# Moving the first expert's gather, loads and low parts into the routing stage

**Trace summary.** One profiled execution on the slowest core, in us unless ns is written; L12 is line 12 of the kernel. 1 busy time (PEld: TensorE's weight loads), 2 busy tenths in 40 slices (PEclk: granted clock), 3 DMA queues, 4 the chain that ended last, 5 costly groups with the idle time before them and its releaser, 6 DMA issues. The chain is left out here.

```text
span 1898.6 us, 37282 instructions
## 1 busy us (share of the span) xinstructions
PE 1635.4 (86%) x15058; PEld 1277.9 (67%) x15058; DVE 1292.4 (68%) x1743; ACT 855.2 (45%) x1358; POOL 383.0 (20%) x353
## 2 busy tenths in 40 slices
PE   6879899999478889688889699659999999999990
PEld 3647676788357777456656488448888888888870
DVE  6447342044668787679885555678898898898854
ACT  5341302132122323243434554337878787787750
POOL 0002122200213333223333000001121112221203
PEclk8989999999568999899999899869999999999995
DMA  9539599713878999999999624069999999999947
GB/s 339 186 112 359 220 347 375 292 50 127 303 263 336 383 352 419 384 344 365 379 369 382 247 89 157 28 240 358 400 410 410 403 410 405 410 409 406 407 183 285
DMA packets 108656, 585.89 MB, mean 309 GB/s; under 512 B 14673, under 2 KB 20081, under 8 KB 55537
## 3 DMA queue, kind: packets, MB, share of 16 engines
q0 software_dynamic: 46608, 304.43, 42.0%
q1 hardware_dynamic: 61920, 279.59, 37.5%
HBM read 538.00 MB, written 45.97 MB: 308 GB/s over the span
## 5 line engine op out<-in xcount | busy, mean ns | idle before, releaser
L2309 DVE TENSOR_TENSOR e_l<-first_w,first_h 128x1024 fp32r<-128x1024 f32 x256 | 294.7, 1218 | 9.7 <-ACT first_h L2306 7.4
L2306 ACT CAST first_h<-first_w 128x1024 fp32r<-128x1024 f32 x248 | 242.9, 1053 | 43.0 <-DMA first_w<-in_w_gate 28.2
L2268 PE MATMUL ps<-first_h,e_xh 128*128 128x512 f32 x512 | 205.4, 401 | 3.6 <-DVE e_xl L2318 3.6
L2269 PE MATMUL ps<-e_l,e_xh 128*128 128x512 f32 x512 | 203.0, 396 | 0.0
L2270 PE MATMUL ps<-first_h,e_xl 128*128 128x512 f32 x512 | 200.9, 392 | 0.0
L644 PE MATMUL ps<-wh,xh 128*128 128x512 f32 (+1 forms) x432 | 183.8, 426 | 6.2 <-DVE wl L879 6.2
L2387 POOL COPY e_row<-order 128x1 uint32 x32 | 81.0, 2530 | 513.8 <-PE ps L2276 417.3
L645 PE MATMUL ps<-wl,xh 128*128 128x512 f32 (+1 forms) x432 | 174.8, 405 | 0.0
L646 PE MATMUL ps<-wh,xl 128*128 128x512 f32 (+1 forms) x432 | 174.6, 404 | 0.0
L2315 DVE TENSOR_TENSOR e_l<-e_w,e_h 128x1024 fp32r<-128x1024 f32 x128 | 148.2, 1220 | 8.1 <-ACT e_h L2312 8.1
L387 DVE STREAM_TRANSPOSE first_w<-first_w 128x2048 f32<-128x2048 f32 x53 | 121.4, 2298 | 6.5 <-DMA first_w<-in_cache_k,rows 6.3
(11 more groups left out here) (363 smaller groups left out, 3203.6 us busy)
## 6 DMA issues: line engine op xcount, KB each, us to landing
e_w<-in_w_down SPq DMA_DIRECT2D x32, 2048.0 KB, 9.0
first_w<-in_w_up SPq DMA_DIRECT2D x62, 1024.0 KB, 7.9
first_w<-in_w_gate SPq DMA_DIRECT2D x62, 1024.0 KB, 10.9
cat<-in_w_in SPq DMA_DIRECT2D x8, 2048.0 KB, 13.0
ys_d<-e_y SPq DMA_DIRECT2D x32, 512.0 KB, 10.1
ys_d<-cat POOLq DMA_DIRECT2D x1, 8192.0 KB, 32.6
kT<-in_x_prompt SPq DMA_DIRECT2D x8, 512.0 KB, 8.2
first_w<-in_w_out SPq DMA_DIRECT2D x4, 1024.0 KB, 10.5
```

What stands on the lines that cost most here:

```text
L2268: pe.matmul(out, high, w_high, start=first, stop=False)
L2269: pe.matmul(out, high, w_low, start=False, stop=False)
L2306: return act.copy(h13[:, :, kk, :], w13[:, :, kk, :])
L2309: return dve.tensor_tensor(l13[:, :, kk, :], w13[:, :, kk, :], h13[:, :, kk, :].bitcast(F32), ALU.subtract)
```

**Starting point.**

| what | before |
|---|---|
| median of 3 runs | 1904.25 us |
| lowest and highest run | 1897.68 and 1907.9 us |
| span of the profiled execution | 1898.6 us |
| mean granted TensorE clock | 0.923 |
| TensorE (PE) busy | 1635.4 us, 86% |
| VectorE (DVE) busy | 1292.4 us, 68% |
| ScalarE (ACT) busy | 855.2 us, 45% |
| GpSimd (POOL) busy | 383.0 us, 20% |
| transfers | 585.89 MB, mean 309 GB/s |

**Computes.**

```python
def hier_moe(x, w_rg, b_rg, w_re, b_re, w1, w3, w2):
    ...
    lg = (xf @ w_rg + b_rg).astype(jnp.float32)
    g = jnp.argmax(lg, axis=-1)
    ...
    top_v, top_i = lax.top_k(le_g, TOP_K)
    gates = g_gate * jax.nn.softmax(top_v, axis=-1)
    eidx = g[:, None].astype(jnp.int32) * EXPERTS_PER_GROUP + top_i.astype(jnp.int32)
    return grouped_experts(xf, eidx, gates, w1, w3, w2).reshape(B, T, D).astype(x.dtype)
    # grouped_experts, for each block of 128 rows of one expert:
    #     h = jax.nn.silu(xblk @ w1[ei]) * (xblk @ w3[ei])
    #     return h @ w2[ei]
```

**Change tried.** The tiles of the first expert (w2, x, row numbers, low parts) and their semaphores are allocated ahead of the routing block, and parts of the experts' first round move into that block. SyncE loads the first w2 at its start, and the first half of the second expert's w13 when four low parts are made. GpSimd makes six of the eight low parts of the first w13, each when its high part is there, then waits for `order`, copies its first column and issues the gather. VectorE keeps the last two low parts, in the experts' block as before.

```diff
@@ -2135,7 +2135,17 @@
                 logits(TILES - 1)
                 k.chosen = choosing.chain.n
         merging.close()
-        k.first_h13 = k.held.enter_context(nc.sbuf_tensor("first_h13", [P, 2, KD, DE], F32R, side="right"))
+        def held(name, shape, dt=F32):
+            return k.held.enter_context(nc.sbuf_tensor(name, shape, dt, side="right"))
+
+        k.first_h13 = held("first_h13", [P, 2, KD, DE], F32R)
+        k.first_w2, k.first_x, k.first_row = held("first_w2", [P, DE // P, D]), held("first_x", [P, D]), held("first_row", [P, 1], U32)
+        s_row = sem("q_row")
+        k.first_l13 = held("first_l13", [P, 2, KD, DE], F32R)
+        q_high = sem("q_high")
+        k.s_w2, k.s_x = nc.alloc_semaphore("e_w2_"), nc.alloc_semaphore("e_x_")
+        k.s_w13 = [nc.alloc_semaphore("e_w13_0"), nc.alloc_semaphore("e_w13_1")]
+        q_low = sem("q_low")
 
         ext, ei = sb("r_ext", [E, P]), sb("r_ei", [E, P], I32)
         starts = sb("r_starts", [P, 2 * E])
@@ -2145,10 +2155,31 @@
         spare_f, spare_e = sb("r_spare_f", [1, SPARE, E]), sb("r_spare_e", [1, SPARE])
         whose = sb("r_whose", [P, 2, T, E + SPARE], F32R)
         gsum = sb("r_gsum", [P, 2, T])
+        q_order = sem("q_order")
         q_cnt, q_extra, q_start, q_whose, q_ot = sem("q_cnt"), sem("q_extra"), sem("q_start"), sem("q_whose"), sem("q_ot")
         COUNT, START, SUM = 1, 2, 3
 
         with nc.Block() as block:
+            @block.sync
+            def _(sp):
+                sp.dma_start(k.first_w2[:], io["w_down"][0, 0].rearrange("(p j) n -> p j n", p=P)).then_inc(k.s_w2, 16)
+                part = slice(0, KD // 2)
+                sp.wait_ge(q_low, KD // 2)
+                for t, name in ((k.first_w13[:, 0, part], "w_up"), (k.first_w13[:, 1, part], "w_gate")):
+                    sp.dma_start(t, io[name][0, 1].rearrange("(p k) f -> p k f", p=P)[:, part]).then_inc(k.s_w13[0], 16)
+
+            @block.gpsimd
+            def _(pool):
+                for kk in range(KD - 2):
+                    pool.wait_ge(q_high, kk + 1)
+                    pool.tensor_tensor(k.first_l13[:, :, kk, :], k.first_w13[:, :, kk, :], k.first_h13[:, :, kk, :].bitcast(F32),
+                                       ALU.subtract).then_inc(q_low, 1)
+                pool.wait_ge(q_order, 1)
+                pool.tensor_copy(k.first_row[:], k.order[:, 0:1]).then_inc(s_row, 1)
+                pool.wait_ge(s_row, 1)
+                pool.indirect_dma_start(out=k.first_x[:], out_offset=None, in_=k.xn,
+                                        in_offset=bass.IndirectOffsetOnAxis(ap=k.first_row[:], axis=0)).then_inc(k.s_x, 16)
+
             @block.vector
             def _(dve):
                 choosing = Choosing(k, dve, q_ch, lg, t4, t32, u32, le, one, both, prefix, best, e_of, rank, over, shift, ci, mine, hot)
@@ -2186,7 +2217,7 @@
                 chain.link(dve.tensor_scalar(spare_e[:], spare_e[:], float(E - 1), None, ALU.min))
                 dve.tensor_copy(k.spare_of[:], spare_e[:])
                 dve.wait_ge(q_ot, 1)
-                dve.tensor_copy(k.order[:], k.ps[:, SUM, 0:E + SPARE])
+                dve.tensor_copy(k.order[:], k.ps[:, SUM, 0:E + SPARE]).then_inc(q_order, 1)
                 dve.wait_ge(q_ex, 2)
                 chain.link(dve.reduce_sum(gsum[:, 0], t32[:], axis=X))
                 chain.link(dve.tensor_scalar(gsum[:, 1], best[:, 3, :], 1.0, None, ALU.add))
@@ -2197,7 +2228,7 @@
             @block.scalar
             def _(act):
                 for kk in range(KD):
-                    act.copy(k.first_h13[:, :, kk, :], k.first_w13[:, :, kk, :])
+                    act.copy(k.first_h13[:, :, kk, :], k.first_w13[:, :, kk, :]).then_inc(q_high, 1)
                 act.wait_ge(q_both, 3)
                 act.activation(t32[:], t32[:], ACT.Exp).then_inc(q_ex, 1)
                 act.activation(best[:, 3, :], best[:, 3, :], ACT.Exp).then_inc(q_ex, 1)
@@ -2235,17 +2266,15 @@
 
         sem = k.sem
         w13 = k.first_w13
-        h13, l13 = k.first_h13, sb("e_l13", [P, 2, KD, DE], F32R)
-        w2 = sb("e_w2", [P, HB, D])
+        h13, l13 = k.first_h13, k.first_l13
+        w2, x, row = k.first_w2, k.first_x, k.first_row
         h2, l2 = sb("e_h2", [P, HB, D], F32R), sb("e_l2", [P, HB, D], F32R)
-        row = sb("e_row", [P, 1], U32)
-        x = sb("e_x", [P, D])
         xh, xl = sb("e_xh", [P, KD, P], F32R), sb("e_xl", [P, KD, P], F32R)
         hid = sb("e_hid", [P, DE])
         hh, hl = sb("e_hh", [P, HB, P], F32R), sb("e_hl", [P, HB, P], F32R)
         y = sb("e_y", [P, D])
-        s_w13, s_w2 = [sem("e_w13_0"), sem("e_w13_1")], sem("e_w2_")
-        s_row, s_go, s_gp, s_x = sem("e_row_"), sem("e_go"), sem("e_gp"), sem("e_x_")
+        s_w13, s_w2 = k.s_w13, k.s_w2
+        s_row, s_go, s_gp, s_x = sem("e_row_"), sem("e_go"), sem("e_gp"), k.s_x
         s_hi, s_hi2, s_lo, s_lo2, s_use, s_use2 = (sem("e_hi"), sem("e_hi2"), sem("e_lo"), sem("e_lo2"), sem("e_use"),
                                                    sem("e_use2"))
         s_xt, s_xh, s_xl, s_up, s_g, s_h, s_ht, s_hh, s_hl, s_dn, s_yk, s_ys = (
@@ -2342,8 +2371,8 @@
         with nc.Block() as block:
             @block.sync
             def _(sp):
-                def load13(e):
-                    for half in range(2):
+                def load13(e, halves=range(2)):
+                    for half in halves:
                         part = slice(KD // 2 * half, KD // 2 * (half + 1))
                         sp.wait_ge(s_lo, e * KD - (KD // 2 if half == 0 else 0))
                         sp.sem_inc(s_go, 1)
@@ -2360,8 +2389,7 @@
                     sp.sem_inc(s_go, 1)
                     sp.dma_start(one(ys, p), y[:]).then_inc(s_ys, 16)
 
-                sp.dma_start(w2[:], one(W2, 0)).then_inc(s_w2, 16)
-                load13(1)
+                load13(1, [1])
                 load13(2)
                 with sp.Fori(1, E - 2) as e:
                     load2(e)
@@ -2382,7 +2410,9 @@
                 pool.sem_inc(s_use2, HB)
                 pool.sem_inc(s_ys, 16)
                 pool.sem_inc(s_xt, 1)
-                with pool.Fori(0, E) as e:
+                pool.sem_inc(s_lo, KD - 2)
+                pool.sem_inc(s_row, 1)
+                with pool.Fori(1, E) as e:
                     pool.wait_ge(s_xt, e + 1)
                     pool.tensor_copy(row[:], k.order[:, bass.ds(e, 1)]).then_inc(s_row, 1)
                     pool.wait_ge(s_row, e + 1)
@@ -2487,8 +2517,8 @@
                     dve.wait_ge(s_hh, e + 1)
                     low_hidden(dve).then_inc(s_hl, 1)
 
-                for kk in range(KD):
-                    dve.wait_ge(s_hi, kk + 1)
+                dve.wait_ge(s_lo, KD - 2)
+                for kk in range(KD - 2, KD):
                     low13(dve, kk).then_inc(s_lo, 1)
                 dve.wait_ge(s_xh, 1)
                 low_rows(dve).then_inc(s_xl, 1)
```

**Forecast.** The prediction took one thread of short steps, from `order` through the gather to the first product, to set the time. 11 us of delay against 6 us gained made 5 us slower: 1909 us, range 1896 to 1917.

**Outcome.** The kernel needs nearly the same time, 0.3% more.

The changed kernel takes 1910.59 us (median of 20 runs, 1903.02 to 1917.0), the kernel before 1904.76 us in 20 runs (1897.68 to 1909.84). The ratio is 1.003 with a 95% interval of 1.002 to 1.004: slower by some 6 us.

What follows compares the result with a forecast made beforehand.

Steps and rivals of the forecast that it cites:

- The delay: Routing block: six GpSimd subtractions hold up VectorE's two-input steps, delaying the chain by 11 us.
- the two engines exclude each other: Read from the expert loop: a 128x1 GpSimd copy took 3.71 us, ending with VectorE's subtractions; expected in routing's direction too.
- some overlap: Routing block: part of the subtractions' about 14 us coincides with other steps, so 11 us of delay is taken.
- The gain: From `order` to the turn of the first expert's rows: issuing the gather early gains about 6 us.
- the earlier issue: After `order`: GpSimd copies the row numbers at once and issues the gather some 3.7 us earlier.
- the faster landing: First gather: with the w2 load already landed, the 7.3 us to landing might shrink by 2 to 3 us.
- Low parts worth nothing by themselves: Before the first product: VectorE's eight low parts end inside TensorE's 12.48 us gather wait, so removing six alone gains nothing.
- The shift reaches the end whole: From the first product on: TensorE is always busy, so a shift of the first product should move the end equally.
- the early loads add nothing: Routing block: loading w2 and half of the second w13 earlier adds nothing of its own.
- at full clock from the first product on: Expert loop: TensorE is busy all the time at full clock, although the transfers are at their limit too.
- The strongest way to the other side: Routing block: VectorE's short steps are hardly held up, so the gather's 6 us come in full: 1898 us.

**Why the prediction was right, and where a step was off.**

**The main cause.** The kernel became slower because GpSimd's six subtractions of 128x1024 (the low parts of the first expert's weights) block VectorE's routing chain. Six short steps of that chain lasted 13.08 us instead of 1.30, and the table `order`, which says what rows each expert takes, came 29.03 us after the start of the chain instead of 17.22. With the six low parts alone moved, and no early load or gather, it came at 29.03 us too and the kernel took 1916.17 us against 1905.93; with them back on VectorE and the w2 load and the gather still early, it came at 17.23 us and the kernel took 1901.09 us against 1905.93; with three of them it came at 23.17; with nothing but the new places of the tiles, at 17.24. Against these 11.8 us stand 5.5 us gained by the early gather and, in the traces, 1.3 us net from the loop and the part behind it.

**The delay.** The prediction read from the expert loop, where a GpSimd copy could not end before VectorE's subtractions had ended, that the two engines exclude each other, and assumed that it holds in the other direction. It does. One round was a thin basis for it: of the 32 copies of the kernel before, 20 took 3.48 to 3.72 us and ended within 0.1 us after a VectorE subtraction, while others beside the same subtractions took 0.3 to 1.3 us; a waiting instruction can get in between two of the other engine's. The size was forecast as 11 us: six subtractions at up to twice VectorE's 1.15 us, about 14 us, less some overlap. The six took 13.91 us (one every 2.32 us), of which 2.1 overlapped: 11.8 us. The Trainium skill, "SBUF — State Buffer", section "Who interferes with whom", says that a VectorE instruction with two SBUF inputs contends with a GpSimd instruction that reads SBUF, while `tensor_reduce` never contends on this chip, and in its section "Summary: rules for kernel authors" that the second to issue blocks fully until the first has finished; the trace agrees, with 2.01 to 2.33 us for the two-input steps and 0.22 us for the reductions between them. The Trainium skill, "GPSIMD Engine Reference", section "Elementwise — side-by-side cycle accounting", has `tensor_tensor` on 2,048 columns 1.96 times slower on GpSimd; here, on 1,024 columns, one took 2.34 us against 1.22, 1.9 times.

**The gain.** Forecast were about 6 us from issuing the gather early, measured 5.5 (from `order` to the first expert's rows being turned on TensorE 12.45 us before, 6.96 after). Of its two parts, the earlier issue was put too low (3.7 us; the gather left 4.4 us sooner after `order`, 0.73 us instead of 5.11), and the faster landing, put at 2 to 3 us, was 2.8 (4.5 us after its issue instead of 7.3, with no large load beside it). A step was missing, though: the routing block did not end before the gather had landed. GpSimd's part of a block ends with a drain instruction; it ended at 1269.80 us here, 4.81 us long, and the gather landed at 1269.7. TensorE turned the rows about 1.7 us after the landing, and what released it was the clearing of the semaphores between the blocks, not the transfer. That took 1.7 us back. Two more kernels kept the early gather, with three low parts moved and with none: drains of 4.80 and 4.79 us, and again 1.7 us. The wait goes with the landing and is no fixed time after the issue: at the end of the experts' block, where the last gather landed 8.6 to 9.6 us after its issue in the six traces, the drain took 10.0 to 11.0 us and ended 1.3 to 1.4 us after that landing. (No run took the drain away.)

**Low parts worth nothing by themselves.** The prediction's remark that taking low parts from VectorE gains nothing by itself is true for the kernel before, where the gather took longer than VectorE's eight low parts. It stops being true once the gather is early: with it early and the eight parts back on VectorE, the rows were turned 5.5 us sooner after `order`, and the first product still came 0.66 us later than before, behind 9.17 us of low parts. The two moves of the change need each other; the price of the one is twice the gain of the other.

**The shift reaches the end whole, the early loads add nothing.** The prediction had a later first product move the end by as much. It did so only in part. The first product came 6.3 us later, counted from the start of the chain (40.29 us against 34.00), and the last one only 3.8 us later, since the loop became 2.5 us shorter: rounds, one for each expert, of 17.93 instead of 18.00 us. With nothing but the new places of the tiles, a round was 17.92 us and the loop 587.63 us against 590.56. This step of the prediction, that the loop keeps its pace, failed. Nor is TensorE at full clock from the first product on, as was read from one stretch of 100 us: in both kernels the first products ran at a granted clock of 0.50, 0.63 us each, for some 4 to 5 us. In the profiled executions 1.2 us went the other way behind the loop, a part that took 48.5 to 50.7 us over the six traces.

**The sum.** Five us slower were forecast, 1909 us in all; measured are 5.8 us slower and 1910.59 us. The delay less the gain, up to the first product, was 6.3 us in the traces instead of 5, and the whole 4.98, because the shorter loop and the longer end, both put at nothing, together took 1.3 off again: so close a total is in part luck. The strongest way to the other side, steps hardly held up and 1898 us, did not come.

**What to carry to other kernels.**

Before work is moved to an idle engine, look in the trace for what its instructions do to the engine beside it: a short operation of one that ends exactly when long ones of the other end is a sign that they exclude each other. Here six long GpSimd instructions beside a chain of short VectorE steps cost the chain most of their length (11.8 of 13.9 us), because one step got through between two of them, and three cost half of that. Such work is better put where VectorE is idle (not tried here), or cut short. And when a transfer is moved ahead of a block's end, check whether the block waits for it to land, and what stands next in line behind it.

**What was not expected of the hardware.**

- GpSimd keeps VectorE out nearly all the time: between two subtractions (one every 2.32 us) one step and at most one reduction got through. A `TENSOR_SCALAR` with a single input of 128x8 was held as well (2.20 us instead of 0.17).
- A block in which GpSimd had issued a gather ended only after the landing: GpSimd's drain at its end took 4.79 to 4.81 us, and VectorE's idle time between the blocks was 5.89 to 6.30 us with a gather in flight, and 1.86 to 2.44 us without one.
- The places of tiles in SBUF (with the semaphores that moved along) changed a round of the TensorE-filled loop from 18.00 to 17.92 us, at a granted clock of 1.00 in both. Why is open.
